# Hybrid SSD and attention encoder layer on 8 cores: half units of the down projection moved, dt*A arrays on GpSimd, bf16 transposes of the rows, dt projected together with v

## The chip, the cores and the metric

One Trainium2 chip, 8 cores. Each core runs the same program on its own stream: one prompt of 4096 frames and one sample of 64 frames. The time is the device time of the slowest core in microseconds (us). The trace shown is of one profiled execution, on its slowest core (core 5).

## The reference

One encoder layer of width 1024. What is computed for each stream:

```
z, xBC, dt, q, k, v = x @ w_in               # 512 | 1024 | 8 | 512 | 128 | 128 columns
xBC = silu(causal conv of width 4 (xBC))     # xs 512, B 256, C 256 columns
dt  = softplus(dt + bias);  cum = cumsum(dt * a)   within a block
y   = exact state recurrence h = exp(dt a) h + dt x B^T, y = h C, + D*xs; gated RMS norm with silu(z)
o   = attention of 8 query heads over 2 KV heads, window of 2 chunks back, ALiBi, sink in the denominator
h   = LN1(alpha * x + [y, o] @ w_out)
out = LN2(alpha * h + (silu(h @ w_gate) * (h @ w_up)) @ w_down)
```

It also returns the last convolution rows, the final state and the last keys and values of both streams.

## The kernel before

**Tiles and stages.** The prompt is cut into 8 tiles of 512 rows (t = 1 to 8), each of four blocks of 128 rows; the sample is tile 0, of one block. All engines follow one written list, `ORDER`, of items such as `("sc", t, i)`; each engine's program walks the same list and does its share of each item. So the order of the list is the order of every engine's queue, and an item that waits on an engine holds all that stands behind it there. For a tile t from 3 to 7 the list is:

- Stage A, projections of tile t, with the rest of the tile before between them: `z0 z1 q0 q1 k v dt x0..x3` are matmuls of x^T with the weights. `oa3` (output projection of the last block of t-1), `os`/`ob` (row statistics on VectorE, reciprocal root on GpSimd, normalising on ScalarE), `ht0..ht7` (transposes of the normalised rows of t-1 into hT, in float32; the gain and bias of LN1 are applied per partition while the banks are emptied), `la`/`lb` (the second layer norm of t-2: statistics, normalising, and on GpSimd two passes of 1024 columns for gain and bias), and `ha` (the same two GpSimd passes on the rows of t-1) stand between them.
- Stage B, `gu0..gu10`: the gate and up matmuls of t-1 (352 of 512 columns), with the convolution of t (`cv`, `cs`) on VectorE and ScalarE beside them.
- Stage C, the mixer of tile t: `sc` (scores), `dta`/`dtb` (dt*A and its cumulative sum), `L` (the array triangle times dt*A, 128 x 1024, input of `seg`), `fa` (transposes of xs and B, and C B^T), `seg` (segment sums), `MT`, `ya`, `st` (output and state), `bb`/`gn` (gated norm: the product on VectorE, the squares on ScalarE, the root on GpSimd, the scaling on VectorE), `pv` (attention output), `mt` (transposes of both mixers' outputs), `oa` (output projection). Between them stand the 32 half units `dn0..dn31` of the down projection of t-1: a unit is 22 matmuls of 256 columns into one bank, a half unit 11 of them; VectorE empties the bank at the item of the second half. At the end come `xt0..xt3`, the transposes of the next tile's rows.

**Banks.** PSUM has 8 banks. The projections rotate over banks 0 to 3 (`dense`), `dn` over banks 0 and 1, `gu` over all 8, `ht` over 4 to 7, and the mixer's steps take pairs of banks in rotation over three pairs (`two`). `claim` makes the matmuls of a step wait until the step that had the bank before has been emptied by its readers: with three pairs, a step of the mixer waits for the evacuation of the third step before it; a `dn` unit waits for the second unit before it; a projection waits for the fourth before it.

**Queues.** Weights come through a ring of 6 slots, loaded from SyncE's queue out of a bf16 copy that the first tile wrote to memory (`keep`); GpSimd's queue issues the loads of the next tile's rows (`xb`), the output y, and the casting loads of the first tile.

**Names and lines.** `before_stage` says how many half units stand ahead of each kind of item, and the loop below it adds two after `L0` and two after `seg1`. `L1554` empties a `dn` unit, `L1509` is the output projection's evacuation with the residual, `L1411` is `L` on VectorE, `L694` is `L` on GpSimd (used for tiles 0 and 1), `L633` and `L635` are the two GpSimd passes of `ha` and `lb`, `L1292` and `L1294` the row statistics, `L1459` the decay of the state, `L700` and `L703` the root of `bb`, `L1234` is `ob`, `L1345` and `L1350` are VectorE's part of `dt`, `L533` to `L536` are VectorE's evacuations of k.

## Time and profile before

| | us |
|---|---|
| median of 3 runs (lowest, highest) | 1674.29 (1669.86, 1687.13) |
| the profiled execution: time | 1676.31 |
| its span on core 5, granted clock | 1674.7, 0.964 |
| spans of the other cores | 1656.5 to 1674.8 |
| TensorE busy | 1551.9 (93%) |
| VectorE busy | 1030.0 (62%) |
| ScalarE busy | 618.9 (37%) |
| GpSimd busy | 495.4 (30%) |

Busy shares are of the span. "Idle before" in a row of the timeline is the time that the engine stood still ahead of that row, with what released it. The matmuls are pipelined: the busy time of a run of matmuls reaches some 0.16 us over the start of what follows, so distances are best read from start to start.

### The profile page before, as it was taken

The page shows a single profiled execution, that of the slowest core. Times are in us where ns is not written, and L with a number is a line of the kernel's source. Part 1 is how long each engine was busy: PE and PEld are TensorE (multiplying, and loading weights), DVE is VectorE, ACT ScalarE, POOL GpSimd, SP SyncE. Part 2 cuts the span into 40 slices and gives each one's busy share as a digit, 9 for nine tenths or more (in the row PEclk, how much of TensorE's full clock was granted, in tenths as well). Part 3 has the DMA queues.
Part 4 walks back from the last instruction along what each step waited for, and adds up shares of the span by engine and source line. Part 5 has one row for each costly group of instructions (what it writes and reads, how often), then busy time and mean ns, then how long its engine had stood idle before and what let it go on. Part 6 is the DMA issues. An engine that isn't in the chain of part 4 may idle for free.

```text
span 1674.7 us, 32331 instructions; the slowest of 8 cores (1656.5 to 1674.8 us)
## 1 busy us (share of the span) xinstructions
PE 1551.9 (93%) x11048; PEld 961.8 (57%) x11048; DVE 1030.0 (62%) x1598; ACT 618.9 (37%) x1104; POOL 495.4 (30%) x512
## 2 busy tenths in 40 slices
PE   6778999799999999999999999999998999997996
PEld 4544555576447754576447754576447754575455
DVE  3768374575657667586647667586647657485214
ACT  3535332344334443344334443344334443344110
POOL 1123042123900164013801174012800164013803
PEclk9867799899999999999999999999999999998999
DMA  9999379854664354633564354633664445522643
GB/s 200 220 199 128 77 162 212 162 136 125 206 199 106 113 164 152 170 108 115 189 199 109 109 161 154 170 109 103 200 198 94 116 140 166 168 72 81 201 127 112
DMA packets 70834, 248.25 MB, mean 148 GB/s; under 512 B 8912, under 2 KB 9936, under 8 KB 70198
## 3 DMA queue, kind: packets, MB, share of 16 engines
q1 hardware_dynamic: 56528, 196.86, 38.8%
q0 software_dynamic: 13856, 48.79, 16.5%
q8 instruction: 95, 1.56, 0.4%
q14 instruction: 61, 0.50, 0.1%
q10 hardware_dynamic: 294, 0.54, 0.1%
HBM read 245.17 MB, written 39.87 MB: 170 GB/s over the span
## 4 chain that ended last, share of the span: by engine, by line
PE 83%; DVE 7%; issue 4%; DMA 2%; ACT 2%; POOL 1%; DVEq 0%; SPq 0%; ACTq 0%; POOLq 0%
PE bank L1016 36%; PE bank L1048 16%; PE bank L821 7%; PE bank L986 7%; PE bank L808 3%; PE bank L995 2%; PE bank L914 1%; DVE sb_l L1292 1%; PE bank L837 1%; DMA sb_slot<-wp 1%; PE bank L936 1%; PE bank L788 1%; DVE sb_F L1368 1%; PE bank L850 1%; DMA sb_hb<-x 1%
## 5 line engine op out<-in xcount | busy, mean ns | idle before, releaser
L1016 PE MATMUL bank<-sb_hT,sb_slot 128*128 128x512 bf16 x2816 | 614.5, 381 | 3.0 <-DVE sb_hT L1518 2.1
L1016 PEld LDWEIGHTS bank<-sb_hT,sb_slot 128*128 128x128 bf16 x2816 | 275.4, 98 | 335.6 <-issue 15.4
L1048 PE MATMUL bank<-sb_slot,sb_act 128*128 128x256 bf16 x2816 | 334.0, 275 | 15.3 <-DMA sb_slot<-wp 7.6
L1048 PEld LDWEIGHTS bank<-sb_slot,sb_act 128*128 128x128 bf16 x2816 | 273.3, 99 | 54.2 <-issue 21.7
L1539 DVE TENSOR_TENSOR sb_act<-sb_sgf,bank 128x512 bf16<-128x512 f32 x176 | 118.2, 684 | 263.6 <-PE bank L1016 251.3
L1368 DVE SCALAR_TENSOR_TENSOR sb_F<-sb_pre,sb_cf,sb_F 128x512 f32<-128x512 bf16 x192 | 246.6, 1284 | 16.6 <-ACT sb_F L1149 2.7
L1251 ACT ACTIVATE sb_sgf<-bank 128x512 f32<-128x512 f32 x176 | 105.0, 597 | 409.7 <-PE bank L1016 368.1
L821 PE MATMUL bank<-sb_xT,sb_slot 128*128 128x512 bf16 x704 | 159.5, 384 | 0.0
L633 POOL TENSOR_TENSOR sb_hb<-sb_hb,sb_cf 128x1024 f32<-128x1024 f32 x61 | 152.2, 2495 | 20.4 <-ACT sb_hb L1262 19.8
L635 POOL TENSOR_TENSOR sb_hb<-sb_hb,sb_cf 128x1024 f32<-128x1024 f32 x61 | 151.6, 2485 | 9.1 <-POOL sb_hb L633 0.4
L986 PE MATMUL bank<-sb_wout,sb_mix 128*128 128x512 bf16 x528 | 123.1, 388 | 2.5 <-DVE sb_sgf L1453 2.4
L700 POOL TENSOR_SCALAR sb_rms<-sb_rss 128x2 f32<-128x2 f32 x33 | 6.3, 190 | 385.8 <-ACT sb_gn L1223 385.8
L625 POOL TENSOR_SCALAR sb_l<-sb_l 128x1 f32<-128x1 f32 x66 | 16.0, 242 | 346.5 <-DVE sb_l L1294 345.3
L821 PEld LDWEIGHTS bank<-sb_xT,sb_slot 128*128 128x128 bf16 x704 | 69.4, 99 | 80.7 <-issue 9.1
L1554 DVE SCALAR_TENSOR_TENSOR sb_hb<-sb_hb,bank 128x256 f32<-128x256 f32 x128 | 52.7, 415 | 65.0 <-PE bank L1048 64.8
L1509 DVE SCALAR_TENSOR_TENSOR sb_hb<-sb_hb,bank 128x1024 f32<-128x1024 f32 x32 | 39.1, 1221 | 79.3 <-PE bank L986 79.3
L986 PEld LDWEIGHTS bank<-sb_wout,sb_mix 128*128 128x128 bf16 x528 | 51.8, 99 | 61.9 <-issue 14.1
L1292 DVE BATCH_NORM_STATS2 sb_l<-sb_hb 128x6 f32<-128x512 f32 x128 | 81.8, 681 | 2.4 <-issue 1.5
L651 POOL DMA_DIRECT2D sb_hT<-x x28 | 15.2, 557 | 221.9 <-PE bank L1016 221.9
L1229 ACT COPY sb_mix<-bank 128x1024 bf16<-128x1024 bf16 x33 | 33.4, 1012 | 99.4 <-PE bank L977 99.2
L808 PE MATMUL bank<-sb_slot,sb_xT 128*128 128x256 bf16 x512 | 60.2, 280 | 2.6 <-ACT sb_mix L1229 1.3
L1234 ACT ACTIVATE sb_hb<-sb_hb,sb_l 128x1024 f32<-128x1024 f32 x32 | 39.7, 1240 | 50.6 <-POOL sb_l L629 50.6
(257 smaller groups left out, 1902.0 us busy)
## 6 DMA issues: line engine op xcount, KB each, us to landing
sb_slot<-wscr SPq DMA_DIRECT2D x287, 512.0 KB, 4.7
sb_hb<-x SPq DMA_DIRECT2D x32, 512.0 KB, 9.8
y<-sb_hb POOLq DMA_DIRECT2D x32, 512.0 KB, 4.3
sb_slot<-wp POOLq DMA_DIRECT2D x25, 512.0 KB, 10.6
wscr<-sb_slot SPq DMA_DIRECT2D x25, 512.0 KB, 10.3
sb_slot<-wscr SPq DMA_DIRECT2D x28, 384.0 KB, 6.6
sb_hT<-x POOLq DMA_DIRECT2D x28, 256.0 KB, 9.5
wscr<-wp POOLq DMA_DIRECT2D x14, 512.0 KB, 13.2
```

The source lines that it names most:

```text
L633: e.tensor_tensor(out=dst[:], in0=dst[:], in1=cfc(gcol, 1024), op=ALU.mult).then_inc(mine, 1)
L635: e.tensor_tensor(out=dst[:], in0=dst[:], in1=cfc(bcol, 1024), op=ALU.add).then_inc(mine, 1)
L808: m = e.matmul(pt[:, (bb - b) * 256:(bb - b + 1) * 256], x_of(t, kc, bb), sl[:, kc, :], start=kc == 0, stop=kc == 7)
L821: m = e.matmul(pt[:, 0:T], sl[:, kc, cols(cc)], xT[:, kc, :] if t else xT_s[:, kc, :], start=kc == 0, stop=kc == 7)
L986: m = e.matmul(bank(k + dh), mix[par][:, kc, :], wout[:, kc, dh * 512:(dh + 1) * 512], start=kc == 0, stop=kc == 7)
L1016: m = e.matmul(pt, sl[:, kc, cols(jj)], hT[:, kc, :], start=kc == 0, stop=kc == 7)
L1048: m = e.matmul(pt[:, 0:256], act_b[:, f, cols(b)], w_, start=f == 0, stop=f == 21)
L1251: e.activation(out=sg[jj], in_=bank(BK[("gu", t, j, 0)]), func=AF.Silu).then_inc(EV[("gu", t, j, 0)][0], 1)
L1292: e.bn_stats(out=s["st"][:, hh * 6:(hh + 1) * 6], in_=src[:, hh * 512:(hh + 1) * 512]).then_inc(mine, 1)
L1368: e.scalar_tensor_tensor(out=acc[a][:, 0:T], in0=pre_of(t)[:, i, k:k + T], scalar=cf[:, CW + i * 4 + k:CW + i * 4 + k + 1], in1=acc[a][:, ...
L1539: e.tensor_tensor(out=act_b[:, j, :], in0=sg[jj], in1=bank(BK[("gu", t, j, 1)]), op=ALU.mult).then_inc(EV[("gu", t, j, 1)][0], 1)
L1554: e.scalar_tensor_tensor(out=h, in0=h, scalar=ALPHA, in1=bank(BK[("dn", t, u)])[0:p1, 0:256], op0=ALU.mult, op1=ALU.add).then_inc(EV[("dn" ...
```

## The change

- Half units: `before_stage` loses `pv`; single items get their own numbers (`before_item`), and `fa0` gets one after it; the two behind `L0` go. At the end of a mixer the transposes of the next rows get one half unit between their pairs.
- The first half of a tile's first `dn` unit waits for the gate and up products of the first half only (`gu` 10), the second half for all. The rotations of bank pairs and of `gu` are set anew for each tile.
- `L` for blocks 1 to 3 of every tile goes from VectorE to GpSimd; `L0` stays on VectorE.
- For tiles 2 to 7 (`cast_rows`) `ha` runs ahead of the transposes: `ha0` and `ha1` in the mixer, `ha2` and `ha3` in stage A. ScalarE then casts the four row blocks to bf16 (`hc`) into `hrow`, and four `ht` items of 8 bf16 transposes each replace eight of 4 float32 ones; the banks are emptied by plain copies. The order of stage A is written out (`with_proj`).
- dt: the 8 columns of its weights stand behind those of k and v in a memory copy of 264 columns per chunk (`wkv`); from tile 2 on v and dt come from the same matmuls of 136 columns, in two banks of two blocks each, and both the v copy and the addition of dt's bias read each bank before it is free.
- The two memsets ahead of `halo` go to `cv4`.

```diff
@@ for item in main (ORDER)
-            before_stage = {"dtb": 3, "ya": 1, "oa": 1, "pv": 1, "mt": 3}
+            before_stage = {"dtb": 3, "ya": 1, "oa": 1, "mt": 3}
+            before_item = {("seg", t, 0): 1, ("pv", t, 0): 2, ("ya", t, 0): 2, ("seg", t, 1): 1}
...
+                if cast_rows(t):
+                    for b in range(2):
+                        main.insert(main.index(("ob", t, b)) + 1, ("ha", t, b))
...
-                    n = before_stage.get(item[0], 0)
+                    n = before_item.get(item, before_stage.get(item[0], 0))
                     ORDER += queue[:n] + [item]
                     queue = queue[n:]
-                    if item[0] == "L" and item[2] == 0:
+                    if item == ("fa", t, 0):
+                        ORDER += queue[:1]
+                        queue = queue[1:]
+                    if item == ("seg", t, 1) and queue:
                         ORDER += queue[:2]
...
-                ORDER += interleave(queue[:-2], xts) + queue[-2:] if len(queue) > 2 else xts + queue
+                ORDER += xts[:2] + queue[:1] + xts[2:] + queue[1:]
@@ stage A
+                with_proj = {("z", t, 0): [("ob", u, 2), ("ha", u, 2)], ("z", t, 1): [("oa", u, 3)],
+                             ("q", t, 0): [("os", u, 3), ("la",) + late[0]],
+                             ("q", t, 1): [("ob", u, 3), ("ha", u, 3), ("la",) + late[1]],
+                             ("k", t, 0): [("la",) + late[2], ("hc", u, 0)],
+                             ("v", t, 0): [("la",) + p for p in late[3:]] + [("hc", u, 1)],
+                             ("x", t, 0): [("hc", u, 2), ("lb",) + late[0]], ("x", t, 1): [("lb",) + late[1]],
+                             ("x", t, 2): [("hc", u, 3)] + [("ht", u, c) for c in range(4)],
+                             ("x", t, 3): [("lb",) + p for p in late[2:]]}
@@ GpSimd
-                elif st == "L" and t < 2:
+                elif st == "L" and (t < 2 or i):
...
+                    if cast_rows(t):
+                        e.wait_ge(act_n1, no("ob", t, i))
@@ TensorE, v
+                    if t > 1:
+                        for h in range(2):
+                            pt = dense(("v", t, h), 2)
+                            for b in (2 * h, 2 * h + 1):
+                                o = b % 2 * 136
+                                for kc in range(8):
+                                    m = e.matmul(pt[:, o:o + 136], x_of(t, kc, b),
+                                                 slots_kv[slot_of(t, P_KV)][:, kc, 128:264], start=kc == 0, stop=kc == 7)
+                            m.then_inc(pe_v, 1)
+                        continue
@@ TensorE, dn
                     if i == 0:
+                        e.wait_ge(*EV[("gu", t, 10, 1)])
+                    if i == 1:
                         e.wait_ge(*EV[("gu", t, 21, 1)])
@@ ScalarE
+                elif st == "hc":
+                    e.wait_ge(pe_ya, g0(t) + 4)
+                    e.wait_ge(pool_h, HN[(t, i)])
+                    e.copy(out=hrow[:, i, :], in_=hb[t % 2][i][:]).then_inc(act_hc, 1)
@@ VectorE, dt
+                        for h in range(2):
+                            e.tensor_tensor(out=dtpre[:, 2 * h:2 * h + 2, :],
+                                            in0=bank(BK[("v", t, h)])[:, 0:272].rearrange("p (b c) -> p b c", b=2)[
+                                                :, :, 128:136],
+                                            in1=cfc(DTB, 8).unsqueeze(1).broadcast_to([128, 2, 8]),
+                                            op=ALU.add).then_inc(EV[("v", t, h)][0], 1)
+                            e.wait_ge(*EV[("v", t, h)])
@@ SyncE, keep
+                if w == P_KV:
+                    e.dma_start(out=wkv_v[:, :, 0:256], in_=slots[n % RING]).then_inc(kept(w), 16)
+                    e.wait_ge(d_wdt, 16)
+                    e.dma_start(out=wkv_v[:, :, 256:264], in_=wdt[:]).then_inc(kept(w), 16)
+                    return
```

Written out, stage C of a tile is now `sc0 dta dn0-2 dtb L0 fa0 dn3 sc1 dn4 seg0 dn5-6 pv0 MT0 L1 sc2 dn7-8 ya0 fa1 sc3 bb0 dn9 seg1 dn10-11 st0 pv1 gn0 MT1 dn12-14 mt0 L2 sc4 dn15 ya1 fa2 sc5 bb1 dn16 oa0 seg2 st1 pv2 gn1 MT2 os0 dn17-19 mt1 L3 sc6 ob0 ha0 dn20 ya2 fa3 sc7 bb2 dn21 oa1 seg3 st2 pv3 gn2 MT3 os1 dn22-24 mt2 ob1 ha1 dn25 ya3 bb3 dn26 oa2 st3 gn3 os2 dn27-29 mt3 xt0 xt1 dn30 xt2 xt3 dn31`.

## Rows read from the trace of the kernel before

**Rows 1.** The page: busy time of each engine.

```profile
PE 1551.9 (93%) x11048; PEld 961.8 (57%) x11048; DVE 1030.0 (62%) x1598; ACT 618.9 (37%) x1104; POOL 495.4 (30%) x512
```

**Rows 2.** Timeline, TensorE, tile 4: start, us, line, tiles, count [idle before].

```profile
691.42 3.76 PE L1048 MATMUL bank<-sb_slot,sb_act 128*128 128x256 bf16 x33 [0.89 <-DVE sb_act L1539]
...
701.31 0.65 PE L914 MATMUL bank<-sb_Vt,sb_xT 128*128 128x65 bf16 x16 [0.79 <-DVE sb_xT L1434]
...
704.68 0.38 PE L943 MATMUL bank<-sb_xT,sb_idb 128*128 128x512 bf16 x1 [1.08 <-DVE sb_pre L1442]
...
707.35 0.70 PE L936 MATMUL bank<-sb_L,sb_mst_r 128*128 128x512 f32 x2 [0.96 <-DVE sb_sgf L1453]
...
757.93 0.61 PE L788 MATMUL bank<-sb_idb,sb_hT 128*128 128x128 bf16 x8 [0.94 <-ACT sb_mix L1229]
...
782.01 1.06 PE L995 MATMUL bank<-sb_cf,sb_hb 128*128 128x128 f32 x8 [1.08 <-ACT sb_hb L1234]
```

**Rows 3.** Timeline, TensorE, start of stage C in tiles 2 and 8.

```profile
302.35 4.85 PE L1048 MATMUL bank<-sb_slot,sb_act 128*128 128x256 bf16 x22 [4.96 <-DMA sb_slot<-wp]
...
1451.34 0.27 PE L894 MATMUL bank<-sb_uq,sb_ks 128*128 128x256 bf16 x1 [1.12 <-DVE sb_act L1539]
...
1456.08 0.38 PE L875 MATMUL bank<-sb_dtA,sb_cf 128*128 128x32 f32 x2 [0.54 <-DVE sb_dtA L1393]
```

**Rows 4.** Timeline, TensorE: bf16 transposes, v, float32 transposes, dt.

```profile
755.94 1.06 PE L788 MATMUL bank<-sb_idb,sb_hT 128*128 128x128 bf16 x16
...
782.92 1.95 PE L850 MATMUL bank<-sb_slot,sb_xT 128*128 128x128 bf16 x32
784.70 1.04 PE L995 MATMUL bank<-sb_cf,sb_hb 128*128 128x128 f32 x8
785.58 0.94 PE L865 MATMUL bank<-sb_wdt,sb_xT 128*128 128x8 bf16 x32
```

**Rows 5.** Timeline, TensorE and VectorE, from the output projection of block 0 to pv2.

```profile
724.73 1.22 DVE L1509 SCALAR_TENSOR_TENSOR sb_hb<-sb_hb,bank 128x1024 f32<-128x1024 f32 x1 [0.53 <-PE bank L986]
...
724.87 0.39 PE L960 MATMUL bank<-sb_xT,sb_Btok 128*128 128x256 bf16 x2
725.10 1.36 PE L1048 MATMUL bank<-sb_slot,sb_act 128*128 128x256 bf16 x11
726.30 0.65 PE L914 MATMUL bank<-sb_Vt,sb_xT 128*128 128x65 bf16 x16
...
731.74 0.40 DVE L1554 SCALAR_TENSOR_TENSOR sb_hb<-sb_hb,bank 128x256 f32<-128x256 f32 x1
```

**Rows 6.** Timeline, TensorE and VectorE, stage A of tile 5: k, statistics, evacuations.

```profile
779.04 1.89 PE L843 MATMUL bank<-sb_xT,sb_slot 128*128 128x512 bf16 x8
...
781.86 1.29 DVE L1292 BATCH_NORM_STATS2 sb_l<-sb_hb 128x6 f32<-128x512 f32 x2
...
784.91 0.36 DVE L536 CAST sb_ks<-bank 64x192 bf16<-64x192 f32 x1
...
787.34 0.18 DVE L1345 TENSOR_TENSOR sb_dtpre<-bank,sb_cf 128x32 f32<-128x32 f32 x1
```

**Rows 7.** Timeline and one line's durations (min/median/max): VectorE beside GpSimd.

```profile
147.69 1.92 POOL L694 TENSOR_TENSOR sb_L<-sb_cf,sb_dtA 128x1024 fp32r<-128x1024 f32 x1
148.08 2.09 DVE L1459 TENSOR_TENSOR sb_S<-sb_S,sb_edt 128x512 f32<-128x512 f32 x1
...
L1459 DVE TENSOR_TENSOR sb_S<-sb_S,sb_edt x33: 679/681/2093, 96.2 to 1510.1; 128x512 f32<-128x512 f32 x33
...
787.46 2.36 POOL L633 TENSOR_TENSOR sb_hb<-sb_hb,sb_cf 128x1024 f32<-128x1024 f32 x1 [2.47 <-ACT sb_hb L1262]
787.63 2.24 DVE L1350 SCALAR_TENSOR_TENSOR sb_dtw<-sb_dtpre 128x32 f32<-128x32 f32 x1
...
L1292 DVE BATCH_NORM_STATS2 sb_l<-sb_hb x120: 668/677/696, 343.1 to 1666.4; 128x6 f32<-128x512 f32 x120
```

**Rows 8.** Timeline, GpSimd and ScalarE: the root of bb0, and ob1.

```profile
712.31 0.72 POOL L703 TENSOR_TENSOR sb_rrs<-sb_rms,sb_cf 128x2 f32<-128x2 f32 x1
...
747.93 1.24 ACT L1234 ACTIVATE sb_hb<-sb_hb,sb_l 128x1024 f32<-128x1024 f32 x1 [1.46 <-POOL sb_l L629]
```

More of the change, by code:

```diff
@@ L367, in build @@
             else:
-                ORDER += interleave(proj[:-1], side, 1) + proj[-1:] if proj else side
+                if cast_rows(t - 1):
+                    for item in proj:
+                        ORDER += [item] + with_proj.get(item, [])
+                else:
+                    ORDER += interleave(proj[:-1], side, 1) + proj[-1:] if proj else side
             conv = []
@@ L887, in pe_program @@
                             e.wait_ge(act_ab, 6)
+                    if t > 1 and i == 0:
+                        rot["pair"] = 2
                     k = two(("sc", t, i), 2 if gb < 2 else 3)
@@ L1235, in act_program @@
                                  scale=s["rstd"]).then_inc(act_n1, 1)
+                elif st == "hc":
+                    e.wait_ge(pe_ya, g0(t) + 4)
+                    e.wait_ge(pool_h, HN[(t, i)])
+                    e.copy(out=hrow[:, i, :], in_=hb[t % 2][i][:]).then_inc(act_hc, 1)
+                elif st == "ht" and i % 2 == 0 and cast_rows(t):
+                    e.wait_ge(pe_ht, no("ht", t, i))
+                    e.copy(out=hT[:, 2 * i:2 * i + 2, :].rearrange("p c t -> p (c t)"),
+                           in_=bank(BK[("ht", t, i)]).bitcast(BF16)).then_inc(EV[("ht", t, i)][0], 1)
                 elif st == "ht" and i % 2 == 0:
@@ L1335, in dve_program @@
                 elif st == "v":
+                    if t > 1:
+                        for h in range(2):
+                            e.wait_ge(pe_v, pv_no(t) - 1 + h)
+                            e.tensor_copy(out=Vt[:, 1 + 2 * h:3 + 2 * h, :, 0:64],
+                                          in_=bank(BK[("v", t, h)])[:, 0:272].rearrange("p (b c) -> p b c", b=2)[
+                                              :, :, 0:128].rearrange("p b (g d) -> p b g d", g=2)).then_inc(
+                                EV[("v", t, h)][0], 1)
+                        continue
                     e.wait_ge(pe_v, no("v", t))
@@ L1515, in dve_program @@
                     l1n[0] += 3
+                elif st == "ht" and i % 2 == 1 and cast_rows(t):
+                    e.wait_ge(pe_ht, no("ht", t, i))
+                    e.tensor_copy(out=hT[:, 2 * i:2 * i + 2, :].rearrange("p c t -> p (c t)"),
+                                  in_=bank(BK[("ht", t, i)]).bitcast(BF16)).then_inc(EV[("ht", t, i)][0], 1)
                 elif st == "ht" and i % 2 == 1:
```

111 lines of the change are left out of this document (71 added, 40 removed).

## The prediction

> **What bounds the kernel now.** I read the page's busy times first: TensorE is busy 93% of the span [rows 1], so only work or standing time of TensorE counts. Then I read TensorE's timeline over one tile from start to start: tiles 3 to 7 repeat every 188 us. The 352 gate and up matmuls run without a gap; the standing time lies at six places. In the mixer these are the first half unit, pv0, ya0, seg1 and the third transpose of the next rows; in stage A it is the first ht [rows 2]. Last I read VectorE, ScalarE and GpSimd around those places, and asked of each new order what the bank rotation makes a step wait for.
>
> **What goes.**
> - pv0, ya0 and seg1 get more half units ahead of them. Their waits, 0.79 + 1.08 + 0.96 = 2.83 us [rows 2], go in tiles 2 to 8: 19.8 us. The half units do not vanish: what they covered before is priced below.
> - Start of stage C: dn0 no longer waits for the last product (0.89, tiles 3 to 6) [rows 2]; in tiles 7 and 8 the bank pairs fall so that sc0 waits 1.12 and dtb then 0.54 [rows 3]. 4 x 0.89 + 2 x 1.66 = 6.9 us. Tile 2 gains nothing: there the wait is for a weight DMA, 4.96 [rows 3].
> - The half unit between the transposes of the next rows: 0.94 [rows 2], five tiles, 4.7 us.
> - The first ht waits 1.08 for ob3 [rows 2], six tiles: 6.5 us.
> - Transposes: 8 in float32 take 784.70 to 785.58 = 0.88, 0.111 each; 16 in bf16 take 1.06 with a tail of about 0.16, 0.056 each [rows 4]. 32 x 0.055 = 1.76 per tile, six tiles: 10.6 us.
> - dt: its 32 matmuls take 0.94 less the tail, 0.80; v's take 1.78, 0.056 for 128 columns [rows 4]; 136 columns add 6% of it, 0.1. Gain 0.7 in seven tiles: 4.9 us.
>
> Sum 53.4 us.
>
> The Trainium skill (TensorE: Matmul & The Clock Gate, Part 4: PE-mode transpose) gives about 275 ns for a bf16 128x128 transpose in one kernel. By that price for both types the cast would gain 0 and not 10.6 us. The rows have 0.056 us from start to start here, so the measurement decides.
>
> **What comes.** Bank claims and in-order queues are certain from the code; only sizes are estimates.
> - dtb stands for dtA, as tiles 7 and 8 show once dn0 does not wait: 0.54 [rows 3], six tiles: 3.2 us.
> - dn6 opens the unit whose bank dn3's evacuation frees, and that now stands behind VectorE's four operations of fa0: about 0.35, seven tiles: 2.5 us.
> - pv2 claims the pair of oa0. Before, dn15 (1.20) stood between; VectorE finished the evacuation at 724.73 + 1.22 = 725.95 and pv2 ran at 726.30. Without it pv2 could start at 725.10 [rows 5] and waits until about 726.15: 1.05. pv3 claims oa1's pair the same way. 14 x 1.05 = 14.7 us.
> - Parity of half units: dn20 now opens a unit (before, dn19 closed one there) and claims the bank that dn17's evacuation frees. That stands behind os0 and ends at 731.74 + 0.40 = 732.14, 5.84 after pv2; dn20 is reached after pv2 0.49, three half units 3.6, mt1 0.45, sc6 0.44 = 4.98 [rows 4, 5]. With 0.2 of signalling, 1.07; seven tiles: 7.5 us.
> - GpSimd's queue: ha1 stands ahead of bb3. ob1 ends at 749.17 [rows 8]; two passes of 2.36 [rows 7] end at 754.1, the root (0.19 + 0.72 and gaps) at 755.2, gn3 at 756.2; mt3 started 0.45 ahead of 755.94 [rows 4]. Wait 0.87, six tiles: 5.2 us. gn3's delay moves os2 and dn27's evacuation, whose bank dn30 claims: 0.55, 3.3 us.
> - Stage A. VectorE works without a pause from q0's evacuation to dt's addition. k is computed by 779.04 + 1.73; v takes 1.9 and x0's first half 1.73, to 784.4. Its second half claims k's bank, emptied at 785.27 [rows 6]: wait 1.05 with signalling. It ends at 787.2. x1 claims v's first bank, which is free only after the addition of dt's bias; between k and that stand one block's statistics (1.29 + 0.21 and gaps, 1.6 [rows 6]), v's copies 0.75 and statistics again 1.6: 789.4. Wait 2.4. The cast hc3 stands behind x2's evacuation on ScalarE: between 1.01 (a 1024-column copy, page) and 1.24 [rows 8], so the first ht waits about 0.25. Together 3.7 in tiles 3 to 7; in tile 8 one more bank (kvo) shifts the rotation, 4.5. Sum 23 us. The statistics beside ha3 cost nothing more: 120 of them never passed 0.696 [rows 7].
> - Start-up: the copy of k, v and dt weights is written in pieces of 512 and 16 bytes, and SyncE's queue waits for dt's weights with the later keeps behind it. Nothing like it is in the trace; from 0 (no matmul waits for that keep) to 4 us (near the largest DMA wait of TensorE, 4.96 [rows 3]). I take 1.
>
> Sum 60.4 us.
>
> **GpSimd beside VectorE.** An L on GpSimd takes 1.92; a VectorE product of two SBUF arrays that began 0.4 us into it took 2.09 where the median is 0.68, and ended as it ended. A 32-column operation during a 2.36 us pass took 2.24 [rows 7]. So such an operation stands until GpSimd's instruction ends. In the new mixer: L2 starts right behind the root of bb0 (713.03 [rows 8]), and gn0, two products of SBUF arrays, comes 0.1 us later and stands some 1.85; it had 0.65 to spare, so mt0 waits 1.2, seven tiles, 8.4 us. ha0's two passes meet the decay of the state (stands 1.9) and the xdt product (1.15) of block 2; oa1's evacuation is behind them, 0.35 is slack: 2.7 on pv3, six tiles, 16.2 us. Lower end 0, if the operations miss each other; upper end 30, if MT is caught too (1.93 once in three tiles). I take the full 24.6, since each row of both on the engines shows the stand. The removed L on VectorE (3 x 1.22 per tile) brings TensorE nothing: in blocks 1 to 3 no wait of TensorE was for it.
>
> The Trainium skill (GPSIMD Engine Reference, 8. Key points) says that GpSimd shares its SBUF interfaces with VectorE and contends with VectorE instructions that have two SBUF inputs or run in a 2-port mode. It speaks against this part of the change; by it the sum has the 24.6, without it 0. On this rule, the trace agrees (2.09 against 0.68).
>
> **The sum.** -53.4 + 60.4 + 24.6 = +31.6 us. The profiled execution took 1676.3, so 1707.9; it was 2.0 above the median of the runs, 1674.3, against which I forecast: 1706 us.
>
> **Rivals.**
> - Port free: the orders of GpSimd and VectorE slide past each other, since all moves by a microsecond. +7.0: 1681 us. For it: the L1 of each tile meets nothing by my reckoning; against it the rows of both engines.
> - The other side, faster: the new claims cost half. Place: x1 in stage A and pv2, pv3, dn20 in the mixer. If VectorE reaches dt's addition 1.8 us earlier and the evacuation of oa starts as the matmuls end, 60.4 becomes 31, and the port is free: 1674.3 - 53.4 + 31 = 1652 us. It decides for faster when the new waits are below some 3 us a tile. For it: VectorE is busy only 62% [rows 1]; against it: the queue is in order, and at these places it is full.
> - All removed waits are gained and nothing new waits: 1674.3 - 53.4 + 1 = 1622 us.
> - More than the bounds: further steps fall behind ha0, above 1718 us.
>
> **Chances.** Full sum 0.46, port free 0.27, half 0.16, nothing new 0.07, above 0.04. About 1% (16.7 us) is what a measurement of this kernel can tell from no change. Faster than 1657.5: most of half, and nothing new: 0.21. Slower than 1691: the full sum and above: 0.49, with the upper edge of port free in it. Within: 0.30. The range 1648 to 1718 leaves out nothing new, the lower edge of half, and above: less than 0.2. The likeliest case alone spans 1695 to 1714.
>
> **What would show it.** Right: pv2 and pv3 with a wait near 1 us released by L1509; dn20 released by L1554; x0's second half and x1 in stage A waiting 1 and 2.4 for VectorE; gn of block 0 and the state decay of block 2 at twice their median or more; no wait of 0.8 to 1.1 left at pv0, ya0 and seg1. Wrong: a tile period under 186 us, waits at x1 under 1 us, or VectorE's durations at their medians in the mixer.

## The result, and the profile after

The changed kernel took 1729.81 us (median of 5 runs, 1721.2 to 1919.31) against 1674.29 before. Over the runs that no disturbance touched the ratio is 1.034, interval 1.029 to 1.040: 3.4% slower. (Runs in which the cores of a die ran at a lower granted clock for long are left out of every ratio below; the medians still hold them.)

The page of the changed kernel, its first lines and two groups of its part 5 (line, engine, operation, out<-in, count, busy time, mean ns, idle time before and what ended it):

```profile
span 1739.3 us, 31793 instructions; the slowest of 8 cores (1703.6 to 1739.3 us)
PE 1576.9 (91%) x10696; PEld 958.4 (55%) x10824; DVE 968.3 (56%) x1579; ACT 637.1 (37%) x1116; POOL 521.7 (30%) x533
PEclk9767799999999999999999999999999999998887
...
L1121 PE MATMUL bank<-sb_slot,sb_act 128*128 128x256 bf16 x2816 | 350.8, 283 | 14.1 <-DVE sb_hb L1656 7.2
...
L866 PE MATMUL bank<-sb_xT,sb_slot 128*128 128x512 bf16 x686 | 168.4, 401 | 21.6 <-DVE sb_dtpre L1434 14.5
```

VectorE lost 62 us of busy time, 1030.0 [rows 1] to 968.3, as the change has it, and the kernel became slower. TensorE is busier (1576.9 against 1551.9) with less to do: part of its instructions ran at a lower clock.

The slowest core of this profile is core 2, whose last gate stage ran at a granted clock of 0.81 (from 1600 to 1700 us), as core 3's did; the six others were done by 1720.4. I read the repeating tiles in it, which that end does not touch. From one dtb to the next it takes 195.2 us for tile 4 and 195.0 for tile 5; before, 188.0 and 189.5. Where TensorE stood in the first of the two (the waits of TensorE from 711.97 to 907.15: line, what it waited for, total, times, longest):

```profile
PE bank L866 <- DVE sb_dtpre L1434: 2.1, 1, 2.1
PE bank L976 <- DVE sb_hb L1607: 2.1, 2, 1.1
PE bank L998 <- DVE sb_xT L1532: 1.9, 1, 1.9
PE bank L1037 <- DVE sb_gn L1583: 1.8, 2, 1.4
PE bank L1121 <- DVE sb_hb L1656: 1.0, 2, 0.9
PE bank L866 <- DVE sb_ks L570: 0.9, 1, 0.9
PE bank L931 <- DVE sb_dtA L1492: 0.5, 1, 0.5
PE bank L1022 <- DVE sb_xT L1532: 0.4, 1, 0.4
PE bank L976 <- issue: 0.2, 1, 0.2
```

Top to bottom: x1 behind dt's addition; pv2 and pv3 behind the evacuations of oa; seg3; mt0 (0.42) and mt3 (1.39); the half units dn6 (0.16) and dn20 (0.86); the second half of x0; dtb; st of block 1; 0.2 that nothing listed explains. Together 10.9 us. The tile of before stood 6.1 us in all, [rows 2] among it. The waits alone explain 4.8 of the 7.2 us, and the faster transposes and dt should have taken 2.5 off, so 4.9 are missing. Most of it shows in the timeline of TensorE (start, duration, line, count, idle before), behind pv3 and behind the wait of x1:

```profile
759.30 0.70 PE L998 MATMUL bank<-sb_L,sb_mst_r 128*128 128x512 f32 x2 [1.86 <-DVE sb_xT L1532]
759.84 0.39 PE L1022 MATMUL bank<-sb_xT,sb_Btok 128*128 128x256 bf16 x2
761.36 0.81 PE L976 MATMUL bank<-sb_Vt,sb_xT 128*128 128x65 bf16 x16 [1.12 <-DVE sb_hb L1607]
761.98 5.28 PE L1121 MATMUL bank<-sb_slot,sb_act 128*128 128x256 bf16 x33
...
812.40 8.75 PE L866 MATMUL bank<-sb_xT,sb_slot 128*128 128x512 bf16 x32 [2.10 <-DVE sb_dtpre L1434]
821.20 1.95 PE L1059 MATMUL bank<-sb_idb,sb_up 128*128 128x128 bf16 x32
```

33 matmuls of 256 columns took 5.28 us. The same 33 at full clock take 3.77; 32 of 512 columns took 8.75, at full clock 7.07. The two stretches by engine (window, busy times with counts, granted clock PEclk, share of the DMA engines, GB/s):

```profile
761.00:765.00 4.00, 3.64 (x31) 2.80 (x32) 3.16 (x8) 1.42 (x2) 0.81 (x2) 0.58 0.01 2
812.40:816.00 3.60, 3.60 (x10) 1.36 (x11) 1.03 (x4) 2.92 (x4) 1.44 (x5) 0.57 0.20 66
```

The granted clock is 0.58 and 0.57, most of the way from 2.4 to 1.2 GHz, right behind the two places where the engine had stood. A fall of the clock, in what follows, is such a drop to the lower of its two levels. That is 1.51 + 1.68 = 3.2 us a tile in which TensorE counts as busy and no wait is listed. The last 1.7 us I could not place.

The same execution holds a comparison of its own, since the clock did not fall on every core. From dtb of tile 5 to dtb of tile 6 cores 0 and 2 have the same waits of TensorE: 2.1 at x1, 2.1 at pv2 and pv3, 1.9 at seg3, and only mt3 differs, about 1.1 against 1.6. The stretch on core 0 and on core 2 (columns as above):

```profile
904.97:1096.24 191.27, 180.70 (x1257) 109.04 (x1257) 113.76 (x186) 76.96 (x131) 60.83 (x59) 1.00 0.46 144
907.15:1102.15 195.00, 183.18 (x1242) 110.48 (x1257) 114.37 (x186) 77.04 (x131) 60.78 (x59) 0.98 0.48 141
```

The program is the same and the waits nearly so, the granted clock is 1.00 on the one and 0.98 on the other, and the tile takes 3.7 us more. The clock is thus worth some 3.7 us of such a tile, the longer wait at mt3 with it. Before, this tile took 189.5, so that the waits, less the gains of the change, cost it 1.8. In the stretch of tile 4 the clock held behind x1 on core 0, after the same wait:

```profile
811.91 7.07 PE L866 MATMUL bank<-sb_xT,sb_slot 128*128 128x512 bf16 x32 [2.10 <-DVE sb_dtpre L1434]
```

Why seg3 waits, on GpSimd and VectorE in the same tile (same columns):

```profile
752.78 2.36 POOL L675 TENSOR_TENSOR sb_hb<-sb_hb,sb_cf 128x1024 f32<-128x1024 f32 x1
755.28 2.61 POOL L677 TENSOR_TENSOR sb_hb<-sb_hb,sb_cf 128x1024 f32<-128x1024 f32 x1
```

```profile
753.41 2.28 DVE L1557 TENSOR_TENSOR sb_S<-sb_S,sb_edt 128x512 f32<-128x512 f32 x1
755.61 0.41 DVE L1518 TENSOR_TENSOR sb_cbm<-bank,sb_cf 128x256 f32<-128x256 f32 x1
755.94 0.68 DVE L1523 TENSOR_TENSOR sb_xdt<-bank,sb_dtall 128x512 bf16<-128x512 bf16 x1
756.79 1.65 DVE L1529 TENSOR_TENSOR sb_xT<-sb_xdt,sb_edt 128x512 bf16<-128x512 bf16 x1 [0.17 <-DVE sb_xdt L1523]
758.37 0.68 DVE L1532 TENSOR_TENSOR sb_xT<-bank,sb_cf 128x512 bf16<-128x512 bf16 x1
```

The first product of two SBUF arrays takes 2.28 us beside ha's first pass, and a second one, 0.69 elsewhere, takes 1.65 beside the other. The operation between them that reads a bank keeps its time. The two lengthened instructions add 2.6 us, and seg3 waits for what is behind them.

### The profile page after: what moved, and what is told of

It is laid out like the page before. It is cut to its first block, busy times and chain, and to the rows that moved or that the text cites. A ratio compares the mean times of both kernels' runs of the same rounds, so it can differ in the third digit from the quotient of the medians.

```text
span 1739.3 us, 31793 instructions; the slowest of 8 cores (1703.6 to 1739.3 us)
## 1 busy us (share of the span) xinstructions
PE 1576.9 (91%) x10696; PEld 958.4 (55%) x10824; DVE 968.3 (56%) x1579; ACT 637.1 (37%) x1116; POOL 521.7 (30%) x533
## 4 chain that ended last, share of the span: by engine, by line
PE 74%; DVE 13%; issue 7%; DMA 2%; ACT 2%; POOL 1%; DVEq 0%; SPq 0%; another core or an unknown queue 0%; ACTq 0%; POOLq 0%
PE bank L1087 35%; PE bank L1121 12%; PE bank L866 7%; PE bank L1048 5%; PE bank L853 4%; DVE sb_l L1373 3%; PE bank L976 1%; DVE sb_F L1576 1%; DVE sb_hb L1607 1%; PE bank L833 1%; PE bank L882 1%; DMA sb_slot<-wp 1%; DVE sb_gn L1583 1%; DVE sb_uq L1411 1%; PE bank L1007 1%
## 5 line engine op out<-in xcount | busy, mean ns | idle before, releaser
L1087 PE MATMUL bank<-sb_hT,sb_slot 128*128 128x512 bf16 x2756 | 624.2, 387 | 6.1 <-DVE sb_hT L1620 1.6
L1087 PEld LDWEIGHTS bank<-sb_hT,sb_slot 128*128 128x128 bf16 x2816 | 279.1, 99 | 346.1 <-issue 63.5
L1121 PE MATMUL bank<-sb_slot,sb_act 128*128 128x256 bf16 x2816 | 350.8, 283 | 14.1 <-DVE sb_hb L1656 7.2
L1121 PEld LDWEIGHTS bank<-sb_slot,sb_act 128*128 128x128 bf16 x2816 | 280.5, 101 | 63.0 <-issue 23.0
L1472 DVE SCALAR_TENSOR_TENSOR sb_F<-sb_pre,sb_cf,sb_F 128x512 f32<-128x512 bf16 x192 | 189.6, 988 | 16.7 <-ACT sb_F L1222 2.3
L866 PE MATMUL bank<-sb_xT,sb_slot 128*128 128x512 bf16 x686 | 168.4, 401 | 21.6 <-DVE sb_dtpre L1434 14.5
L675 POOL TENSOR_TENSOR sb_hb<-sb_hb,sb_cf 128x1024 f32<-128x1024 f32 x61 | 144.2, 2364 | 96.7 <-ACT sb_hb L1307 72.9
L677 POOL TENSOR_TENSOR sb_hb<-sb_hb,sb_cf 128x1024 f32<-128x1024 f32 x61 | 150.2, 2463 | 8.8
L736 POOL TENSOR_TENSOR sb_L<-sb_cf,sb_dtA 128x1024 fp32r<-128x1024 f32 x26 | 50.1, 1927 | 139.3 <-PE bank L998 116.5
L742 POOL TENSOR_SCALAR sb_rgate<-sb_rgate 128x2 f32<-128x2 f32 x33 | 6.3, 191 | 227.7 <-ACT sb_gn L1296 227.7
```

The source lines that it names most:

```text
L675: e.tensor_tensor(out=dst[:], in0=dst[:], in1=cfc(gcol, 1024), op=ALU.mult).then_inc(mine, 1)
L677: e.tensor_tensor(out=dst[:], in0=dst[:], in1=cfc(bcol, 1024), op=ALU.add).then_inc(mine, 1)
L866: m = e.matmul(pt[:, 0:T], sl[:, kc, cols(cc)], xT[:, kc, :] if t else xT_s[:, kc, :], start=kc == 0, stop=kc == 7)
L1087: m = e.matmul(pt, sl[:, kc, cols(jj)], hT[:, kc, :], start=kc == 0, stop=kc == 7)
L1121: m = e.matmul(pt[:, 0:256], act_b[:, f, cols(b)], w_, start=f == 0, stop=f == 21)
L1472: e.scalar_tensor_tensor(out=acc[a][:, 0:T], in0=pre_of(t)[:, i, k:k + T], scalar=cf[:, CW + i * 4 + k:CW + i * 4 + k + 1], in1=acc[a][:, ...
```

## Experiments

All ratios are to the kernel before, run on the same chip in the same rounds. Experiments 1 to 4 ran on one chip, 5 to 8 on a second and 9 to 11 on a third; the kernel before had medians of 1664, 1666 and 1677 us there. The changed kernel ran beside none of them, so its 1.034, and ratios from different groups, can't be subtracted from one another to a few tenths of a per cent; what the argument rests on are distances inside the traces, and they too come from different chips. "Tile" is the time from dtb of one tile to dtb of the next (tile 4 to 5), "first distance" that from tile 1 to tile 2. Where no core is named, they are those of the slowest core.

**1. Fill the standing time with matmuls that change nothing.** They write a bank that is claimed and not read.

```
+                    if st == "x" and i == 1 and 2 < t < LAST:
+                        warm(bank(claim([6, 7], ("fill", t), 0)), 9)     # ahead of x1
...
+                    if t > 1 and i == 2:
+                        warm(bank(k + 1), 5)                             # behind st of block 2
```

> The changed kernel with dummy matmuls of 512 columns where TensorE stands: 9 (1.9 us) ahead of x1 in tiles 3 to 7, 5 (1.1 us) behind st2 in tiles 2 to 8; they write banks that nobody reads, and no step gets ready earlier. Theory clock: the miss of the forecast is TensorE's granted clock, which is 0.58 in the 4 us behind the wait at pv3 and 0.57 in the 4 us behind the wait at x1, and it falls because the engine stood. Then the filled waits keep the clock at 1.00, 32 matmuls of x1 and x2 take 7.1 us again and not 8.75, the three half units behind pv3 3.8 and not 5.3, and the tile period goes from 195.1 to about 192. The fall behind pv3 may stay, since the wait of 1.86 at seg3 ahead of it is not filled. Rival load: the clock falls by the chip's power limit or at fixed times whatever the engine did before; more matmuls change nothing or make it worse: period 195 or more.

Measured: 1.021 (1.019 to 1.023), tile 191.7 against 195.2. TensorE behind the first of the two places, and then the clock at both:

```profile
749.30 0.70 PE L1000 MATMUL bank<-sb_L,sb_mst_r 128*128 128x512 f32 x2 [1.85 <-DVE sb_xT L1536]
749.85 0.39 PE L1024 MATMUL bank<-sb_xT,sb_Btok 128*128 128x256 bf16 x2
750.08 1.24 PE L808 MATMUL bank<-sb_xT,sb_idb 128*128 128x512 bf16 x5
...
751.85 3.77 PE L1125 MATMUL bank<-sb_slot,sb_act 128*128 128x256 bf16 x33
```

```profile
751.50:755.50 4.00, 4.00 (x50) 3.63 (x48) 3.31 (x8) 0.93 (x2) 0.46 (x1) 1.00 0.00 0
800.60:804.20 3.60, 3.60 (x17) 1.65 (x18) 1.02 (x4) 2.94 (x4) 1.45 (x5) 1.00 0.17 65
```

Seg3 still waits 1.85, and what stood ahead of pv3 and x1 is filled; both start no earlier for it. The matmuls behind are back at 3.77 and 7.07 us with the clock at 1.00. On this core the next tile (5) took 195.2 us all the same: there the clock fell again behind pv3 (33 matmuls in 4.60 us) and mt3 waited 2.00 for 1.14, while on the seven others that tile took 191.4. Over all eight cores the clock fell at x1 of tiles 3 to 7 in 29 of 40 cases in the changed kernel and in none of 40 with the filling; in tile 8, where x1 is not filled, it fell on 7 of 8 cores of the same run. Behind pv3 of tiles 2 to 7 it fell in 42 of 48 cases in the changed kernel, in 34 in experiment 2, which leaves that place unfilled on the same chip, and in 16 here. So 3.2 of the 7.2 us a tile are the clock's matmuls: work of no use puts it back at x1, and behind pv3 in most cases. This is the part that my forecast had not priced.

**2. The statistics of the last rows behind dt.**

```
-                             ("v", t, 0): [("la",) + p for p in late[3:]] + [("hc", u, 1)],
+                             ("v", t, 0): [("hc", u, 1)],
+                             ("dt", t, 0): [("la",) + p for p in late[3:]],
```

> The changed kernel with the statistics of the fourth block (la3) behind dt instead of ahead of it in stage A. Theory queue and clock: x1 waits for the addition of dt's bias, which stands behind 1.6 us of statistics; the wait of 2.10 at x1 falls to about 0.5, the clock stays at 1.00 behind it, the tile period goes from 195.1 to about 191.8 (1.6 of wait and 1.7 of clock). Rival next in line: VectorE is full there, so the statistics delay the halo copy and with it x0's evacuation and the casts; the wait moves to x2 or to the first transposes, period 194 or more.

Measured: 1.020 (1.018 to 1.021), tile 193.8 on the slowest core and 190.9 to 191.1 on the seven others. The wait ahead of x1 falls from 2.10 to 0.61 and x1 and x2 run in 7.07 us, but the first ht now waits 0.95 for ScalarE's cast. Behind pv3 nothing was changed. In this tile the clock falls there on the slowest core alone (33 matmuls in 5.92 us); on core 0 the same waits, 1.86 and 1.12, are followed by 33 matmuls in 3.77. In the next tile it falls on six cores. So the theory's tile of 191.8 is met where the clock holds, and the waits in the mixer do not bring the fall every time.

**3. ha of rows 0 and 1 out of the mixer, to the head of stage A.**

```
-                if cast_rows(t):
-                    for b in range(2):
-                        main.insert(main.index(("ob", t, b)) + 1, ("ha", t, b))
...
-                with_proj = {("z", t, 0): [("ob", u, 2), ("ha", u, 2)], ...
+                with_proj = {("z", t, 0): [("ha", u, 0), ("ha", u, 1), ("ob", u, 2), ("ha", u, 2)], ...
```

> The changed kernel with ha0 and ha1 of each tile at the head of stage A instead of in the mixer. Theory port: ha0's two GpSimd passes hold VectorE's operations with two SBUF inputs in block 2, and ha1 holds bb3's root in GpSimd's queue. Then seg3's wait of 1.86 and mt3's of 1.4 go, pv3's of 1.12 stays near 1.0, the clock no longer falls behind pv3, and the period goes from 195.1 to about 190.5. Rival orders: the waits in block 2 come from the moved half units and L3, not from ha; seg3 keeps more than 1 us and the period stays over 193.5.

Measured: 1.005 (1.004 to 1.007): the largest part of the loss is gone with this one edit. Tile 187.9. TensorE and the clock at the same two places:

```profile
739.48 0.82 PE L995 MATMUL bank<-sb_L,sb_mst_r 128*128 128x512 f32 x2
...
741.48 0.65 PE L973 MATMUL bank<-sb_Vt,sb_xT 128*128 128x65 bf16 x16 [0.95 <-DVE sb_hb L1604]
741.97 3.77 PE L1118 MATMUL bank<-sb_slot,sb_act 128*128 128x256 bf16 x33
...
789.19 7.07 PE L863 MATMUL bank<-sb_xT,sb_slot 128*128 128x512 bf16 x32 [2.10 <-DVE sb_dtpre L1431]
```

```profile
741.50:745.50 4.00, 4.00 (x49) 3.63 (x50) 3.32 (x8) 0.87 (x2) 0.30 (x1) 1.00 0.00 0
789.20:792.80 3.60, 3.60 (x17) 1.65 (x18) 1.02 (x4) 2.94 (x4) 1.45 (x5) 1.00 0.22 86
```

The waits of seg3 (1.86) and mt3 (1.39) are gone and pv3 waits 0.17 less: 3.4 us. So is the fall of the clock behind pv3, and also the one at x1, although x1 still stands 2.10 us. What stays open is what decides it: on cores 0 and 1 of the changed kernel the same wait of x1, with the same waits ahead of it in the tile, was followed by no fall either, and here the clock falls at x1 of tile 3 on all eight cores (0 of 8 in tiles 4, 5 and 6). What the runs show is how often: with less standing in the tile the falls get rare. 3.4 + 3.2 = 6.6 of the 7.3 us are accounted for; the other 0.7 were not placed.

**4. Half units as before.** The order of half units of the kernel before, everything else changed (the entry "pv": 1 back, before_item empty, two half units behind L0 in place of the one behind fa0).

> The changed kernel with the half units of the mixer in the order of before. Theory orders: pv2's 0.95, pv3's 1.12 and dn20's 0.86 go (2.9 us), pv0, ya0 and seg1 get back 0.5 to 1.0 each (2.8 at most, less since L1 is off VectorE); with fewer waits together behind block 2 the clock may hold there (1.5). Period 192 to 195. Rival port: the waits in block 2 are set by VectorE behind ha0, and the order of the half units does not matter: seg3 waits more, period 196 or more.

Measured: 1.024 (1.022 to 1.026), tile 193.5, against 1.034 (of other rounds) and 195.2 for the new order. With the old order pv0 stands 2.29 us and seg1 0.96 in place of pv2, dn20 and part of seg3, and the clock falls behind pv0 (11 half-unit matmuls take 2.21 us, elsewhere 1.36). Moving the half units is therefore not what gains in this kernel as changed. With GpSimd's passes out of the mixer (experiments 5 and 6), a few more of them ahead of blocks 1 to 3 are worth 1.0 us a tile; the old order was not tried there.

**5. and 6. On the way to a faster version.** Experiments 2 and 3 together; then the same with more half units:

```
-            before_item = {("seg", t, 0): 1, ("pv", t, 0): 2, ("ya", t, 0): 2, ("seg", t, 1): 1}
+            before_item = {("seg", t, 0): 1, ("pv", t, 0): 2, ("ya", t, 0): 2, ("seg", t, 1): 1,
+                           ("mt", t, 0): 2, ("pv", t, 2): 1, ("mt", t, 1): 2, ("pv", t, 3): 1}
```

> Two edits on the changed kernel: ha of rows 0 and 1 at the head of stage A (as in the run before this one that came to 1.0051 of the kernel before), and the dt chain of a tile ahead of the row statistics la of the last rows. Base: tile 4 took 187.6 us there, with 0.87 us of waiting ahead of the second half of x0 and 2.10 ahead of x1, and TensorE ran x1 and x2 (32 matmuls) at 7.07 us, so no clock had fallen there. Theory A (the 2.10 us are VectorE's work ahead of dtpre, and standing costs what it lasts where the clock stays): the wait ahead of x1 falls to about 0.6, the first ht waits about 0.9 on ScalarE's casts as it did when the statistics alone were moved; the tile comes to 186.2 to 187.2 us, and the time to 0.998 to 1.003 of the kernel before. Rival B (the wait ahead of x1 is cover for ScalarE's and GpSimd's rows, which are late anyway): the 1.5 us come back ahead of ht or of the first gate matmul, tile 187.4 to 187.8, ratio 1.004 to 1.006.

> The same two edits and, with them, more half units of the down projection ahead of mt of block 0 (2), pv of block 2 (1), mt of block 1 (2) and pv of block 3 (1); the new order ahead of block 1 stays. Base: in the run with ha moved alone pv of block 2 waited 0.96 us, a half unit 0.86, pv of block 3 0.95, and mt of block 0 0.57 in every tile. Theory A (these are late results of VectorE, 0.1 us of TensorE's work in front covers 0.1 us): three of the four waits go, some 2.5 us a tile, while blocks that lose their half units get at most 1 us back; tile 184.5 to 186, ratio 0.990 to 0.998. Rival B (VectorE is the bound of blocks 1 to 3, and half units moved ahead add their evictions of 0.4 us to its queue): the waits move to mt of block 3 and to the transposes of the next rows; tile within 0.5 us of that of the kernel without this edit.

Measured: 1.005 (1.003 to 1.007), tile 187.3; and 1.001 (0.999 to 1.003), tile 186.3. The second is 1.7 us faster than the kernel before in this tile, and from dtb of tile 2 to dtb of tile 8 it takes 1134.6 us against 1149.1, 14 less; it still took the same time. The loss is ahead of these tiles: the first distance is 223 to 228 us on all cores of the two runs, where the kernel before has 210 to 211 on the six cores of its trace whose clock was not low there, and experiment 8, on the same chip, 210 to 212. TensorE's wait list of core 4 in experiment 6, and the DMA that SyncE's queue issued at 43.1 us (second fence: duration in ns of the issue, time to landing in us):

```profile
PE bank L865 <- DMA sb_slot<-wscr: 15.4, 1, 15.4
```

```profile
L604 SPq DMA_DIRECT2D wkv<-sb_wdt x1: 6385/6385/6385, 43.1 to 43.1; - x1
DMA to landing us min/median/max: 23.9/23.9/23.9
```

The eight columns of dt's weights are written to the wide copy in 1024 pieces of 16 bytes; that held the queue 6.4 us. The k and v columns go ahead of it in 1024 pieces of 512 bytes. One slot load issued at 88.2 us then took 91.8 us to land (89 to 102 on the eight cores), where the ones issued at 81 to 85 us in the kernel before took 42 to 58. In all variants of the changed kernel so far some core waited 3 to 16 us for such a slot, and in the kernel before none.

**7. L of blocks 1 to 3 back on VectorE**, with ha out of the mixer as in 3.

> Changed kernel with ha of rows 0 and 1 at the head of stage A, and the arrays L = dt*A of blocks 1 to 3 back on VectorE; half units, bf16 transposes and merged dt as changed. Theory A (GpSimd's L stretches the VectorE instruction beside it: two gn instructions took 2.37 us together instead of 0.87 twice): without it the wait of mt of block 0 (0.57) goes, but VectorE has some 1.2 us more in each of three blocks, of which pv of blocks 2 and 3 (0.96 and 0.95 of waiting now) and the half unit (0.86) show most: tile 188 to 190.5, ratio 1.007 to 1.018. Rival B (moving L freed VectorE of time that it did not need, and its contention is what costs): tile 186 to 187.5, ratio below 1.004.

Measured: 1.009 (1.007 to 1.011), tiles 3 to 5 187.1 to 189.0 against 187.5 to 187.9. The waits of mt0 (0.57) and of st of block 1 (0.44) go, no other in the list moves by 0.1. The longer tiles are those in which the clock falls at x1 (tile 4: 188.8 on the slowest core, 187.1 on the seven others); without a fall the mean of the three is 187.5, against 187.7 in experiment 3. The difference in the ratio lies elsewhere, in part in the first distance (217 to 228 us here, 207 to 220 in experiment 3, on another chip). So in the repeating tiles where L is made matters little: my 8.4 us for mt0 was too much.

**8. One part of the change alone, on the kernel before:** L of blocks 1 to 3 on GpSimd.

```
-                elif st == "L" and t < 2:
+                elif st == "L" and (t < 2 or i):
```

> The kernel before with one part of the change alone: the arrays L of blocks 1 to 3 on GpSimd from the second tile on. Everything else, the half units' order and the float32 transposes among it, is as before. Base: tile 188.0 us, waits ahead of pv of block 0 0.80, ya of block 0 1.08, seg of block 1 0.96. Theory A (as the forecast had it: GpSimd beside VectorE makes mt of block 0 wait, and nothing that TensorE waits for becomes earlier, since the three waits lie ahead of block 1): mt of block 0 waits 0.4 to 1.2 us more, tile 188.3 to 189.2, ratio 1.001 to 1.005. Rival B (the freed VectorE shortens its queue ahead of seg of block 1 and of the waits of the row ends): tile 186.5 to 187.8, ratio 0.993 to 0.999.

Measured: 1.008 (1.005 to 1.010), tile 190.0 against 188.0 (core 3, whose lines follow). Beyond either theory: the wait grew at pv0, not at mt0. VectorE, GpSimd and TensorE there:

```profile
692.56 2.19 DVE L1431 TENSOR_TENSOR sb_xT<-sb_xdt,sb_edt 128x512 bf16<-128x512 bf16 x1 [0.17 <-DVE sb_xdt L1425]
694.67 0.68 DVE L1434 TENSOR_TENSOR sb_xT<-bank,sb_cf 128x512 bf16<-128x512 bf16 x1
```

```profile
692.31 1.89 POOL L694 TENSOR_TENSOR sb_L<-sb_cf,sb_dtA 128x1024 fp32r<-128x1024 f32 x1 [6.65 <-PE bank L936]
```

```profile
695.61 0.65 PE L914 MATMUL bank<-sb_Vt,sb_xT 128*128 128x65 bf16 x16 [2.29 <-DVE sb_xT L1434]
...
696.58 2.55 PE L1048 MATMUL bank<-sb_slot,sb_act 128*128 128x256 bf16 x11
```

L1 on GpSimd starts 0.25 us ahead of VectorE's product of xdt, which takes 2.19 instead of 0.69, and pv0 waits 2.29 instead of 0.80. The 11 matmuls behind it take 2.55 us instead of 1.36, wait and clock again. But on core 2 the clock did not fall in this tile, after the same wait of 2.29:

```profile
695.41 1.36 PE L1048 MATMUL bank<-sb_slot,sb_act 128*128 128x256 bf16 x11
```

Its tile took 189.7, only 0.3 less, since ya0 behind it then waits 1.3 us, a wait that the slower matmuls cover on the other cores. So a fall costs less than its matmuls lose where the next step has to wait anyway; here nearly all of the loss is the wait.

**9. Another part alone, on the kernel before:** the wide copy. K and v are kept and loaded with dt's columns beside them, dt is projected on its own as before.

```
+                if w == P_KV:
+                    e.dma_start(out=wkv_v[:, :, 0:256], in_=slots[n % RING]).then_inc(kept(w), 16)
+                    e.wait_ge(d_wdt, 16)
+                    e.dma_start(out=wkv_v[:, :, 256:264], in_=wdt[:]).then_inc(kept(w), 16)
+                    return
```

> The kernel before with one part of the change alone: k, v and dt weights kept together in DRAM, in rows of 264 columns (a write of 1024 pieces of 512 bytes, and one of 1024 pieces of 16 bytes), and k and v loaded from there into a slot 264 wide from the second tile on. dt is still projected by matmuls of its own. Base: in every variant of the changed kernel a slot load of tile 2 landed 3 to 16 us after TensorE wanted it in most cores, in the kernel before in none; the 16-byte write held the queue that issues the loads for 6.4 us (43.1 to 49.5), and the load of the first x piece of tile 2 landed at 179 us where it landed at 126 in the kernel before. Theory A (these small pieces are the cause, at a time when the transfers are the bound): dtb of tile 1 to dtb of tile 2 goes from 209.6 to 216 to 225 us on most cores, TensorE waits 3 to 15 us for a slot, ratio 1.004 to 1.009, nothing changes from tile 3 on. Rival B (the late loads come from the changed order of work in tile 1): that distance stays at 209 to 212, no wait for a slot read back, ratio 0.998 to 1.002.

Measured: 1.002 (1.000 to 1.004), below theory A's range and inside rival B's by the ratio. The trace is clear all the same: tiles 3 to 7 are those of before to 0.2 us, and the first distance is 217.5 to 229.4 us on the eight cores. Seven of them waited 3.8 to 13.9 us for a slot read back, core 2 did not. Core 6:

```profile
PE bank L834 <- DMA sb_slot<-wscr: 13.7, 1, 13.7
```

The write with the wide load is thus a cause of the late slots by itself; which of its pieces does it, those of 512 or those of 16 bytes, was not separated. Cores 2 and 3, with a granted clock of 0.73 between 85 and 200 us, waited 0 and 3.8; cores 0, 6 and 7, at 0.82 and 0.83, 10.1, 13.7 and 13.9. A slower TensorE would come to the slot later, when more of it has landed; but core 1, at 0.83, waited 6.4, and cores 4 and 5, at 0.71 and 0.72, 9.7 and 8.4, so this is a tendency and not shown. It may also be a reason for the small ratio: cores 4 and 5 of the kernel before's profile had the low clock in this stretch (0.73 and 0.74) and 223 us, the kernel's time is that of its slowest core, and on such a core the late loads cost little more. What lowers the clock of a core there was not found.

**10. The wide copy written late**, on the kernel of experiment 6. Tile 2 loads k and v and projects dt as before; the copy is written from DRAM when the weights of tile 3 are called for, around 343 us.

```
+                if n == load_no[(3, 0)]:
+                    e.wait_ge(d_wdt, 16)
+                    e.dma_start(out=wkv_v[:, :, 0:256], in_=wscr_v[P_KV]).then_inc(kept(P_KV), 16)
+                    e.dma_start(out=wkv_v[:, :, 256:264], in_=wdt[:]).then_inc(kept(P_KV), 16)
...
-                    if t > 1:        # v with dt's columns, its copies and dt's addition
+                    if t > 2:
```

> Changed kernel with ha of rows 0 and 1 at the head of stage A, dt ahead of the row statistics, more half units ahead of blocks 1 to 3 (these three as in the run that came to 1.0007), and with them the wide rows written only when the first weights of tile 3 are called for (around 300 us), from the copy in DRAM; tile 2 loads k and v as the kernel before and projects dt by itself. Base: tiles 3 to 6 of that run took 186.0 to 187.3 us (before 188.1 to 189.5), but dtb 1 to dtb 2 took 226 us (before 209.6 to 212). Theory A (the wide write at 38 to 50 us makes the loads late): dtb 1 to dtb 2 returns to 208 to 213, tile 2 gains one dt of its own (0.7 us), the rest stays; time 10 to 15 us below that run, ratio 0.991 to 0.994. Rival B (the late loads come from the changed order): 226 stays, ratio 1.000 to 1.002. Rival C (the write at 300 us makes the gate weights late in turn): dtb 2 to dtb 3 grows by 3 us or more, ratio 0.994 to 0.999.

Measured: 0.993 (0.989 to 0.998), faster than the kernel before, though only by 0.2% at the interval's upper end; the core spans of the profiled execution are 1640.2 to 1665.9 us. First distance 209.8 to 211.0 on seven cores and 214.4 on core 5, tiles 186.0. In the first distance no slot read back is waited for any more; what TensorE still waits for there on a slot is the load out of the given weights (core 6):

```profile
PE bank L1122 <- DMA sb_slot<-wp: 5.7, 2, 5.4
```

The load that took 89 to 102 us to land takes 43 to 57, and the late copy's small pieces land 5.8 to 8.8 us after their issue. Theory A, but for core 5, which is 1.4 us above its first distance; the distance from tile 2 to 3 did not grow either (196.7 against 197.0). This version comes out ahead of both kernels, and it holds all four parts of the change.

**11. The same edit alone on the changed kernel.**

> The changed kernel with this one edit alone: the wide rows written only at about 300 us, tile 2 loading k and v and projecting dt as before. Base: the changed kernel came to 1.0344 of the kernel before, some 7 us a tile of it in tiles 2 to 7. Theory A: it gives back what TensorE waits for slots in tile 2, 3 to 13 us, so dtb 1 to dtb 2 is 209 to 213 us, and nothing else: ratio 1.024 to 1.031. Rival B (those waits are of the first part, which has other reasons): ratio 1.031 to 1.036.

Measured: 1.026 (1.020 to 1.032), inside theory A's range, but its interval touches that of the changed kernel (1.029 to 1.040). The waits for a slot are gone, from 3.0 to 13.2 us on six cores of the changed kernel to none. Yet the first distance is still 221 to 224 us, where the theory had 209 to 213: all eight cores had a clock of 0.73 or 0.74 from 85 to 200 us in this execution, as six of eight had in that of the changed kernel. So the 8 us of the medians can't be put down to the loads by this run alone.

## Why the prediction was wrong

It said 1706 us and slower with 0.49; the time was 1730, slower than the range's upper end of 1718. The direction was right, and so were the places of most of its waits; its sum was 24 us short. By its own steps:

- What goes. The waits of pv0, ya0, seg1, the first half unit, the third transpose and the first ht are gone, as said. Float32 transposes against bf16: 32 now take 1.95 us with their tail, 0.056 each, as said.
- dtb 0.54 as said, and the sums and the readings of rows come out, but for mt3: by the times given (755.49 and 756.2) its wait is 0.71, and the text has 0.87. dn6 0.16 for 0.35; pv2 0.95 for 1.05; dn20 0.86 for 1.07; the second half of x0 0.86 for 1.05; x1 2.10 for 2.4; first ht 0 for 0.25; dn30 nothing for 0.55. All a little too high.
- GpSimd beside VectorE. The place and the cause of the 16.2 us were right (state decay 2.28, xdt product 1.65), the consequence was one place too late: seg3 itself waits 1.86, and pv3 then 1.12 in all, 2.98 against 1.05 + 2.7. mt0 was over-sized, 0.42 for 1.2. mt3 waits 1.39 for 0.87.
- The sum of the waits came to 10.9 us a tile against 13.1 forecast. Had standing been the only price, the tiles would not have come out above the forecast, and with the waits too high by 2.2 us a tile a hit would have been luck.

**The step that failed** is the one under all of them: each new wait was priced at its own length. In the changed kernel TensorE ran at a granted clock of 0.57 and 0.58 behind pv3 and x1, and 65 matmuls took 3.2 us more, in tile 4. From dtb of tile 2 to dtb of tile 8, on core 6 of the changed kernel and on core 5 of the kernel before (the third value from the end is the granted clock):

```profile
308.98:1504.16 1195.18, 1120.77 (x7667) 677.55 (x7665) 692.94 (x1116) 464.50 (x792) 373.93 (x364) 0.98 0.45 143
306.99:1456.08 1149.09, 1107.77 (x7857) 685.28 (x7857) 754.01 (x1134) 446.74 (x780) 353.93 (x346) 1.00 0.50 148
```

1195.2 us at 0.98 are some 24 us lost to the clock, as an estimate; over the eight cores it comes to 14 to 26 us, in the kernel before to at most 0.5. That is of the size of the whole miss. The cores bear it out among themselves: core 0, with 14 us lost, takes 1183.6 us for the stretch, 11.6 less than core 6. Cores 0 and 2 in tile 5 differ by little else, and experiment 1 gave most of it back with the waits at seg3, pv3 and x1 left as late as they were; experiments 4 and 8 show the fall behind pv0. No term and no bound of the sum held it. Beside it, the waits in tile 2 and at its end were longer than in the others (seg3 3.9, x1 3.6), which I had not worked out.

**A second step was mis-sized**: the start-up at 1 us, with 4 as its upper bound, taken from the nearest DMA wait. TensorE waited 3.0 to 13.2 us for a slot in tile 2 on six of the eight cores of the changed kernel, up to 16.5 in its variants. I had looked for who waits for that write, and not for what queues behind it: the loads of tile 2 are issued by the same queue at a time when the transfers are the bound (DMA share about 1.0). Experiment 10 against 6 puts it at some 12 us (from 1.0007 to 0.9933 of 1666), or 10 to 18 by the first distances, 224 to 228 against 210 to 214; the two ran on different chips, so the size is rough. Experiments 9 and 10, that the waits come with the early write and go with it, do not depend on that.

The two overlap in the first distance, where a core at 0.73 may hide late loads. Core 6 of after and core 5 of before both had the low clock there. From dtb 2 to dtb 8 after takes 46.1 us longer, in the first distance 1.5, and at the end 2.5 less; the spans differ by 45.6. The forecast had 30.6 without its start-up term. Take the 24 us of the clock off the 46.1, and the waits less the gains come to 22: less than forecast. The other 10 us of the medians' 55 can't be split between loads and clock.

The Trainium skill (GPSIMD Engine Reference, 8. Key points) says that GpSimd contends with VectorE instructions of two SBUF inputs. On this rule the traces of the changed kernel (2.28 against 0.68) and of experiment 8 (2.19 against 0.69) agree, and in the changed kernel the operations between them that read a bank kept their times (0.41, 0.68).

## What to carry to other kernels

A new wait of TensorE costs its length, and the granted clock may fall behind it: that was worth 3.7 us of a tile here and only 0.3 where the next step had to wait anyway. Price both, with the clock as a range, and compare cores of one execution on which it fell and did not. Before a long pass is moved to GpSimd, list VectorE's products of two SBUF arrays that will run beside it; the ones in a chain that TensorE waits for decide. A write in small pieces is to be priced by what lands late behind it, so it belongs to a time when the transfers are not the bound.
